# Output projection, router and embedding gate by blocks of 128 tokens, with the scale of the norm moved into logits and sigmoid

### What does this kernel compute?

```python
def chunk_gated_delta_rule(...):
    ...
    sol = lax.linalg.triangular_solve(lower, rhs, left_side=True, lower=True, unit_diagonal=True)
    u, w = sol[..., :dv], sol[..., dv:]
    qk = jnp.einsum('bhnid,bhnjd->bhnij', q, k) * decay
    q_in = q * jnp.exp(g)[..., None]
    k_out = k * jnp.exp(g[..., -1:] - g)[..., None]
    g_end = jnp.exp(g[..., -1])
    xs = tuple(jnp.moveaxis(t, 2, 0) for t in (q_in, k_out, u, w, qk, g_end))
    def step(state, inp):
        q_c, k_c, u_c, w_c, a_c, ge = inp
        v_new = u_c - jnp.einsum('bhcd,bhdv->bhcv', w_c, state)
        o = jnp.einsum('bhcd,bhdv->bhcv', q_c, state) + jnp.einsum('bhij,bhjv->bhiv', a_c, v_new)
        state = state * ge[..., None, None] + jnp.einsum('bhcd,bhcv->bhdv', k_c, v_new)
        return state, o
...
def hierarchical_moe(...):
    ...
    p_group = jax.nn.softmax((ht @ w_router_group).astype(jnp.float32), axis=-1)
    g_prob, g_idx = lax.top_k(p_group, 1)
    e_logits = (ht @ w_router_expert).astype(jnp.float32).reshape(t, MOE_GROUPS, MOE_EXPERTS_PER_GROUP)
    in_group = e_logits[jnp.arange(t), g_idx[:, 0]]
    p_exp = jax.nn.softmax(in_group, axis=-1)
    e_prob, e_local = lax.top_k(p_exp, MOE_TOP_K)
    e_prob = e_prob / jnp.sum(e_prob, axis=-1, keepdims=True)
    expert_idx = g_idx * MOE_EXPERTS_PER_GROUP + e_local
    expert_w = g_prob * e_prob
    return routed_experts(ht, expert_idx, expert_w, w_gate_up, w_down).reshape(b, s, d)
...
def reference(...):
    ...
    for i in range(DEPTH):
        j = i // N_MIXERS
        h = rms_norm(x, norm_mix_g[i])
        if i % N_MIXERS == 0:
            x = x + gated_deltanet(h, gdn_w_in[j], gdn_conv_w[j], gdn_a_log[j], gdn_dt_bias[j],
                                   gdn_norm_g[j], gdn_w_out[j])
        else:
            x = x + mla_attention(h, cos, sin, mla_w_in[j], mla_q_norm_g[j], mla_kv_norm_g[j],
                                  mla_w_q_up[j], mla_w_kv_up[j], mla_w_out[j])
        h = rms_norm(x, norm_ffn_g[i])
        x = x + hierarchical_moe(h, moe_router_group[i], moe_router_expert[i],
                                 moe_w_gate_up[i], moe_w_down[i])
        gate = jax.nn.sigmoid(rms_norm(x, norm_ple_g[i]) @ ple_w_gate[i])
        x = x + (p[i] @ ple_w_proj[i]) * gate
    return rms_norm(x, final_norm_g)
```

### Which lines change?

In the recurrent stage the product of the inverse with the decayed keys (`w_product`) is gone: each chunk now multiplies the keys with the state (`k_state`), VectorE forms the residual from it, and the inverse is applied to the residual. The causal mask is put on the decay by GpSimd ahead of its use, the z projection is kept in the output tile, and two copies of GpSimd are gone. The slots of the last head pair hold the output projection of heads 0 to 5 (`output_ahead`), added to the rows by VectorE.

```diff
+    OUT = (0, 1, 4, 6, 0, 1, 0, 1)
+    OUT_AFTER = (0, 0, 0, 0, 1, 2, 5, 6)
+    assert sum(FILL) == 2 * T * AHEAD
...
+                if it < LAST:
+                    sp.wait_ge(S["projected"], 6 * K_HEADS)
+                    load_early_rows(sp, g, 1, a["gdn_w_out"][0], S["ahead_in"], 0, AHEAD)
+            sp.wait_ge(S["ahead_product"], 2 * T)
+            load_early_rows(sp, g, 1, a["gdn_w_out"][0], early_in, AHEAD)
...
-                for i in range(2):
-                    wait(pe, "TT", 2 + 2 * NL, it, 2 * NL + i + 1)
-                    wait(pe, "k_beta", 2, it, i + 1)
-                    each(bank[2 + i], s.kbg[i], s.TT[i]).then_inc(S["w_product"], 1)
                 for c in range(T):
+                    if c > 0:
+                        for i in range(2):
+                            wait(pe, "state", 6, it, 2 * (c - 1) + i + 1)
+                            pe.matmul(bank[5 + 2 * i][:, 1, :], s.kT[:, c, :], s.S[i][:, :], start=True, stop=True)\
+                                .then_inc(S["k_state"], 1)
+                        for i in range(2):
+                            pe.matmul(bank[4 + 2 * i][:, c, :], s.S[i][:, :], s.qin[i][:, c, :], start=True, stop=False)
                     for i in range(2):
                         if c == 0:
-                            wait(pe, "w_neg", 2, it, i + 1)
+                            wait(pe, "TT", 2 + 2 * NL, it, 2 * NL + i + 1)
+                            rhs = s.vb[i]
                         else:
-                            wait(pe, "v_new", 8, it, 2 * (c - 1) + i + 1)
-                        last = pe.matmul(bank[2 + i][:, c, :], s.TT[i][:, c, :], s.vb[i][:, c, :], start=True, stop=c == 0)
-                        if c > 0:
-                            wait(pe, "state", 6, it, 2 * (c - 1) + i + 1)
-                            last = pe.matmul(bank[2 + i][:, c, :], s.W[i][:, c, :], s.S[i][:, :], start=False, stop=True)
-                        last.then_inc(S["v_product"], 1)
+                            wait(pe, "residual", 6, it, 2 * (c - 1) + i + 1)
+                            rhs = s.r[i]
+                        pe.matmul(bank[2 + i][:, c, :], s.TT[i][:, c, :], rhs[:, c, :], start=True, stop=True)\
+                            .then_inc(S["v_product"], 1)
+                    if c == 0:
+                        wait(pe, "q_in", 2, it, 2)
+                        wait(pe, "QKT", 2, it, 2)
+                        wait(pe, "k_out", 2, it, 2)
+                        wait(pe, "T", 2 * NL, it, 2 * NL)
                     for i in range(2):
-                        if c == 0:
-                            wait(pe, "q_in", 2, it, i + 1)
-                            wait(pe, "QKT", 2, it, i + 1)
-                            wait(pe, "k_out", 2, it, i + 1)
-                            wait(pe, "T", 2 * NL, it, 2 * (NL - 1) + i + 1)
-                        if c > 0:
-                            pe.matmul(bank[4 + 2 * i][:, c, :], s.S[i][:, :], s.qin[i][:, c, :], start=True, stop=False)
                         wait(pe, "v_new", 8, it, 2 * c + i + 1)
-                        pe.matmul(bank[4 + 2 * i][:, c, :], s.vn[i][:, c, :], s.QKT[i][:, c, :], start=c == 0, stop=True)\
-                            .then_inc(S["o"], 1)
                         if c < T - 1:
                             pe.matmul(bank[5 + 2 * i][:, 0, :], s.kout[i][:, c, :], s.vn[i][:, c, :], start=True, stop=True)\
                                 .then_inc(S["state_product"], 1)
+                    for i in range(2):
+                        pe.matmul(bank[4 + 2 * i][:, c, :], s.vn[i][:, c, :], s.QKT[i][:, c, :], start=c == 0, stop=True)\
+                            .then_inc(S["o"], 1)
...
+                    wait(dve, "exp_diff", 4, it, 3 + i)
+                    dve.tensor_tensor(s.A[i], s.E[i], cols(s.st[:, i, NBETA, :]), ALU.mult).then_inc(S["A_decay"], 1)
...
+                    for i in range(2):
+                        wait(dve, "k_state", 6, it, 2 * c + i + 1)
+                        wait(dve, "v_beta", 2, it, i + 1)
+                        dve.scalar_tensor_tensor(out=s.r[i][:, c + 1, :], in0=bank[5 + 2 * i][:, 1, :],
+                                                 scalar=s.st[:, i, NBEG, c + 1:c + 2], in1=s.vb[i][:, c + 1, :],
+                                                 op0=ALU.mult, op1=ALU.add).then_inc(S["residual"], 1)
...
+            def ahead(frm, to):
+                for o in range(frm, to):
+                    dve.wait_ge(S["ahead_product"], o + 1)
+                    xv = g.x[:, o // 2, 512 * (o % 2):512 * (o % 2) + 512]
+                    dve.tensor_tensor(xv, g.bank[OUT[o]][:, :], xv, ALU.add).then_inc(S["ahead_added"], 1)
...
-                act.activation(s.zn[i], bank[i], ACT.Silu).then_inc(S["z_next"], 1)
+                act.activation(oT[:, bass.ds(2 * n + i, 1)], bank[i].unsqueeze(1), ACT.Silu).then_inc(S["z_next"], 1)
```

```diff
+def stage_out_route(nc, g, m, a, layer, tag, w_dram, early, early_in, done, free_now, free_later):
+    NS = HEADS - EARLY - done
...
+            for dst, src in ((m.wr[:, :, 0:GROUPS], a["moe_router_group"]), (m.wr[:, :, GROUPS:], a["moe_router_expert"])):
+                sp.dma_start(dst, src[layer].rearrange("(p k) n -> p k n", k=KD)).then_inc(m.wr_in[layer], 16)
+            for i in free_now:
+                load_expert(sp, m, a, layer, i, i, m.loaded[layer][i])
+            for i, heads_used in free_later:
+                sp.wait_ge(*((used, heads_used) if heads_used else (mm, 2 * T)))
+                load_expert(sp, m, a, layer, i, i, m.loaded[layer][i])
+            sp.wait_ge(logits, T)
+            sp.wait_ge(squares, T)
+            load_expert(sp, m, a, layer, NBUF, EXPERTS - 1, m.loaded[layer][NBUF])
+            sp.wait_ge(m.rows_zeroed, 16 * K_HEADS)
...
+            def turn(t):
+                for h in range(2):
+                    pe.wait_ge(add, 2 * t + 2)
+                    for k in range(KD // 2):
+                        last = pe.transpose(g.bank[2 * t + h][:, k * P:(k + 1) * P],
+                                            by_place(g.x[:, t, :])[:, KD // 2 * h + k, :], g.ident[:, :])
+                    last.then_inc(tp, 1)
+            def route(t):
+                pe.wait_ge(ev, 2 * t + 2)
+                if t == 0:
+                    pe.wait_ge(m.wr_in[layer], 32)
+                for k in range(KD):
+                    last = pe.matmul(g.bank[0][:, t * N:(t + 1) * N], g.hT[:, k, t * P:(t + 1) * P], m.wr[:, k, :],
+                                     start=k == 0, stop=k == KD - 1)
+                last.then_inc(logits, 1)
+            heads = range(done, HEADS)
+            project(0, heads)
+            project(1, heads)
+            turn(0)
+            project(2, heads)
+            route(0)
+            turn(1)
+            project(3, heads[:-4])
+            route(1)
+            turn(2)
+            project(3, heads[-4:])
+            route(2)
+            turn(3)
+            route(3)
...
                 act.wait_ge(add, 2 * t + 2)
-                square_sums(act, g, t, g.hT[:, :, :].rearrange("p k s -> p (k s)"), squares)
+                to = (t + 1) % T
+                if t == T - 1:
+                    act.wait_ge(logits, 1)
+                act.activation(g.hT[:, :, to * P:(to + 1) * P], dealt(g.x[:, t, :]), ACT.Square,
+                               accum_out=g.ss[:, t:t + 1]).then_inc(squares, 1)
+            act.wait_ge(squares, T)
+            act.activation(g.lnss[:, :], g.ss[:, :], ACT.Ln, scale=1.0 / D, bias=g.eps[:, 0:1]).then_inc(rs, 1)
+            act.wait_ge(rs, 1)
+            act.activation(g.rstd[:, :], g.lnss[:, :], ACT.Exp, scale=-0.5).then_inc(rs, 1)
+            act.wait_ge(rs, 2)
+            act.wait_ge(mm, 2 * T)
+            for t in range(T):
+                act.activation(dealt(g.xn[:, t, :]), by_place(g.x[:, t, :]), ACT.Copy, scale=g.rstd[:, t:t + 1])
...
+            add_rows(0)
+            add_rows(1)
+            take(0)
+            add_rows(2)
+            take(1)
+            take(2)
+            add_rows(3)
+            take(3)
...
+            dve.wait_ge(logits, T)
+            done(dve.tensor_tensor(m.lg[:, :, :], g.bank[0][:, 0:T * N].rearrange("p (t n) -> p t n", t=T), bc(g.rstd, N), ALU.mult))
...
+            ranks = g.bank[1][:, 0:T * EXPERTS].rearrange("p (t e) -> p t e", t=T)
+            dve.tensor_tensor(m.rank[:, :, :], ranks, g.iota_e[:, :].unsqueeze(1).to_broadcast([P, T, EXPERTS]), ALU.add)\
+                .then_inc(vs, 1)
+            dve.tensor_scalar(m.tmp[:, :, :], ranks, float(SLOTS), FAR, ALU.is_ge, ALU.mult).then_inc(vs, 1)
+            count[0] += 2
+            done(dve.tensor_scalar(m.cnt_i[:, :], g.bank[1][:, T * EXPERTS:(T + 1) * EXPERTS], SLOTS - 1.0, None, ALU.add))
+            done(dve.tensor_tensor(m.at[:, :, :], m.rank[:, :, :], m.tmp[:, :, :], ALU.add))
+            for k in range(2):
+                done(dve.tensor_tensor(m.picked[:, :, :], m.at[:, :, :], m.oh[k][:, :, :], ALU.mult))
```

(155 more changed lines are left out.)

427 lines of the change are left out of this document (250 added, 177 removed).

### Where does the old version spend its time?

One profiled execution on the slowest core, in us unless ns is written; L12 is line 12 of the kernel. 1 busy time (PEld: TensorE's weight loads), 2 busy tenths in 40 slices (PEclk: granted clock), 3 DMA queues, 4 the chain that ended last, 5 costly groups with the idle time before them and its releaser, 6 DMA issues. The chain is left out here.

```text
span 2470.8 us, 45054 instructions
## 1 busy us (share of the span) xinstructions
PE 2028.3 (82%) x17415; PEld 1369.8 (55%) x17415; DVE 781.0 (32%) x1927; ACT 513.8 (21%) x1115; POOL 130.1 (5%) x159
## 2 busy tenths in 40 slices
PE   5999999995897677777766889999948687777677
PEld 3466665664644666666653445554447575666443
DVE  1455455663102422222212235550052122222122
ACT  4333323333102000000004223330020000000031
POOL 1221022222000000000001000000000000000010
PEclk8999999998798899998888999999979899888778
DMA  3722332310423599999994111105039999999731
GB/s 89 84 65 62 74 74 49 74 49 4 147 107 139 202 421 423 424 424 423 424 412 169 37 54 32 31 22 199 10 153 386 420 421 424 424 424 423 303 138 43
DMA packets 192796, 511.78 MB, mean 207 GB/s; under 512 B 67521, under 2 KB 134977, under 8 KB 175937
## 3 DMA queue, kind: packets, MB, share of 16 engines
q1 hardware_dynamic: 165632, 485.14, 52.2%
q10 hardware_dynamic: 24768, 16.94, 2.1%
q0 software_dynamic: 2304, 8.39, 1.0%
HBM read 485.60 MB, written 24.81 MB: 207 GB/s over the span
## 5 line engine op out<-in xcount | busy, mean ns | idle before, releaser
L499 PE MATMUL bank<-w_ring,big 128*32 128x128 f32 x8064 | 300.0, 311 | 171.7 <-DMA w_ring<-in_moe_w_down 159.2
L499 PEld LDWEIGHTS bank<-w_ring,big 128*32 128x32 f32 x8064 | 262.2, 125 | 224.7 <-DMA w_ring<-in_moe_w_down 144.8
L1669 PE MATMUL bank<-hT,w_ring 128*128 128x512 f32 x768 | 343.6, 598 | 0.0
L483 PE MATMUL bank<-big 128*128 128x128 f32 x2048 | 283.0, 296 | 31.7 <-DVE dest_now L432 31.7
L483 PEld LDWEIGHTS bank<-big 128*128 128x128 f32 x2048 | 259.7, 206 | 61.0 <-DVE dest_now L432 32.5
L555 DVE TENSOR_TENSOR um<-bank,half 128x128 f32<-128x128 f32 x128 | 37.3, 291 | 632.4 <-ACT sg L590 632.4
L1669 PEld LDWEIGHTS bank<-hT,w_ring 128*128 128x128 f32 x768 | 142.9, 191 | 160.7 <-issue 159.5
L1323 PE MATMUL bank<-w_ring,big 128*128 128x512 f32 x512 | 224.8, 602 | 6.9 <-PEq L1592 5.9
L516 PE MATMUL bank<-w_ring,hTe 128*32 128x256 f32 x2016 | 136.6, 389 | 46.4 <-DVE hTe L567 46.4
L1323 PEld LDWEIGHTS bank<-w_ring,big 128*128 128x128 f32 x512 | 98.8, 193 | 132.9 <-issue 132.9
L594 ACT ACTIVATE y<-bank 128x256 f32<-128x256 f32 x128 | 49.1, 383 | 439.0 <-PE bank L516 431.9
(11 more groups left out here) (306 smaller groups left out, 2403.8 us busy)
## 6 DMA issues: line engine op xcount, KB each, us to landing
w_ring<-in_moe_w_gate_up SPq DMA_DIRECT2D x127, 2048.0 KB, 23.8
w_ring<-in_moe_w_down SPq DMA_DIRECT2D x127, 1024.0 KB, 24.0
rows_out<-y ACTq DMA_DIRECT2D x516, 32.0 KB, 5.6
w_ring<-in_gdn_w_in SPq DMA_DIRECT2D x16, 1024.0 KB, 6.8
w_ring<-in_gdn_w_in SPq DMA_DIRECT2D x16, 512.0 KB, 4.8
w_ring<-in_ple_w_gate SPq DMA_DIRECT2D x2, 4096.0 KB, 12.2
w_ring<-in_gdn_w_out SPq DMA_DIRECT2D x12, 512.0 KB, 8.9
w_ring<-in_mla_w_out SPq DMA_DIRECT2D x12, 512.0 KB, 8.2
```

The lines of the kernel that those rows point to most:

```text
L483: last = pe.matmul(g.bank[k // 4][:, P * (k % 4):P * (k % 4 + 1)], dealt(g.xn[:, t, :])[:, k, :], m.sel[:, t, :], start=t == 0, stop=t == ...
L499: last = pe.matmul(g.bank[2 + j][32 * q:32 * q + 32, 0:P].rearrange("p (h c) -> p h c", h=2), m.xT[side][:, k, SLOTS * i:SLOTS * (i + 1)], ...
L1669: last = pe.matmul(g.bank[PROJ[tile]][:, :], weights(tile)[:, k, :], g.hT[:, k, :], start=k == 0, stop=k == KD - 1)
```

### What were the times without the change?

| | |
|---|---|
| time, median of 3 | 2480.61 us (2473.63 to 2480.99) |
| the profiled execution: time, span | 2472.57 us, 2470.8 us |
| mean granted clock of TensorE | 0.914 |
| busy: TensorE, its weight loads | 2028.3 us (82%), 1369.8 us |
| busy: VectorE, ScalarE, GpSimd | 781.0 us, 513.8 us, 130.1 us |
| moved by DMA | 511.78 MB, mean 207 GB/s |

### Faster or slower?

The kernel now needs 3.7% less time.

The changed kernel takes 2388.48 us (median of 4, 2383.88 to 2392.62), the kernel before 2480.8 us beside it. The ratio is 0.9632, 95% interval 0.9603 to 0.966: 92 us less.

What follows compares the result with a forecast made beforehand. TensorE was taken to bound the recurrent stage, weights the expert stages; gains count where TensorE leaves off between. Terms 13 + 3 + 57 + 17 + 18 = 108, taken as 105, forecast 2376 us, between 2345 and 2412.

Steps and rivals of the forecast that it cites:

- the hidden z projections with the shorter head pairs: Recurrent stage: shorter head pairs save about 13 us over the seven that fill, later z projections hide some 3 us more.
- the length of the expert stages: Expert stages, set by their weights (DMA share 0.99): five experts resident at the start, each stage keeps its length, starting earlier.
- The last head pair and the routing of layer 0: Last pair to first expert, layer 0: projection 113.00 to about 70 us, path behind it 59 to 34; 57 us saved.
- Layer 1: Output projection to experts in layer 1, no work ahead: 25 us less 8, so 17 us saved.
- The embedding gate: Embedding stage, first transpose to products: 35 us becomes about 21, plus 5 of turns inside; 9 us saved per layer, 18 in both.
- The deferred arithmetic: Routing arithmetic, about 15 us of VectorE, falls in the second turn of experts, where the buffers ahead absorb it.
- A head pair: Recurrent stage: 14 matmuls instead of 22 at 0.22 us, less some waiting: about 1.8 us saved a pair.
- the waiting in the longer chain: Head pairs: some waiting in the chain through both vector engines, taken off the matmul saving to give about 1.8 us a pair.
- Starting the z projections later: Recurrent stage: starting the z projections later was to hide some 3 us more.
- 13 + 3: Terms of the sum: 13 us from seven head pairs that fill, and 3 us from later z projections.

### Why was the prediction right, and where its terms were off?

The forecast was 2376 us, 105 us less; it came out at 2388 us, 92 us less. The main cause of the gain is that TensorE no longer stands still so long between the stages: from the last head pair to the first expert product of layer 0 it took 245.3 us before and 189.3 after, and the experts' stream of weights starts that much earlier. Three parts of the change were taken out one at a time. Without the six heads of output projection inside the last head pair the kernel took 36 us longer. With part of the routing arithmetic put back ahead of the experts it took 31 us longer, for two layers. With the old combine, norm and gate stages in place of the fused one it took 21 us longer. That makes 88 of 92 us, but each of the three is uncertain by about 10 us, and that they add up was not tested. The rest of the change brought savings and losses that nearly cancel.

That the total came within 13 us is in part luck. By the traces, the two steps that failed (the hidden z projections with the shorter head pairs, and the length of the expert stages) are 32 us off between them; the embedding gave 5.5 us more than forecast, and by the traces alone, where the changed kernel's run is its slowest, the gain would be 80 us and not 92.

Point by point:

- *The last head pair and the routing of layer 0 save 57 us.* They saved 56.0 us, but the forecast's own parts add up to 60: 43 for the projection from 113 to 70 us, less 8 for turns and logits in it, and 25 for the path behind it. The pair was to stay as long and came out 5 us longer, 78 us instead of 73; the projection with turns and logits took 77 us where the parts give 78; the path from its end to the first expert product took 34.4 us against 34 forecast and 59.2 before. So a slip of 3 us in the addition hid most of the pair's 5 us, and the hit is luck to that extent. The half clock was part of the price: with the slots empty, 20.2 us of idle time are followed by a stretch at a granted clock of 0.50, the lower of the two levels, 1.2 GHz; filled, the clock stands at 1.00 and 0.91 there. The Trainium skill, "TensorE: Matmul & The Clock Gate", "What's actually happening", names the same two states, slow after idle time and fast after sustained work; this trace agrees.
- *Layer 1 saves 17 us, 25 on the path less 8 for turns and logits.* It saved 18.2 us: 24.4 on the path less 6.2.
- *The embedding gate saves 9 us a layer.* It saved 13.0 and 10.5 us. In layer 0, 35.4 us ahead of the products became 19.9, where 21 were summed, and the turns among the products cost 2.6 us, where 5 were allowed: both parts of this term were too cautious. In layer 1, 32.8 us ahead of the products became 19.7.
- *The deferred arithmetic is absorbed by the experts.* Right: 15.8 us of VectorE cause one wait of 7.04 us there, and with them ahead of the experts in both layers the kernel took 31 us longer.
- *A head pair saves 1.8 us.* It saved 0.9: from one pair's last sum to the next it took 70.92 us before and 70.01 us after. The 79 us that the prediction gave a pair was a mistake of reading, a window cut by eye and taken for a pair; the sum did not use it. The saving of eight products at 0.22 us is all of the 1.8, so the waiting in the longer chain, which the prediction named, was put at nothing. Each chunk behind the first now goes TensorE, VectorE, TensorE, ScalarE, TensorE, VectorE, and takes 2.7 us for ten products, where ten took 2.26 us. That is a reading of the traces; no run put the old chain back.
- *Starting the z projections later hides 3 us.* This step failed, and its sign was wrong: the first pair began its filled slots at 102.15 us instead of 90.74. The prediction looked at TensorE's order alone. The change also put the z activations last on ScalarE, behind the decay, where the kernel before had them ahead of it, and so TensorE waited 8.87 us for a bank. With only these activations moved ahead of the decay the kernel took 9 us less. Even so, from the projection's first product to the work behind it, it took 53.3 us against 53.6 before, so the 3 us did not appear. The size varies from run to run: other kernels with the same order waited 5.8 to 7.5 us.
- *Each expert stage keeps its length.* This step failed too, by 9.5 us in the two layers (+5.8 and +3.7). The products kept their time to 2 to 3 us (1.6 more in layer 0, 3.2 less in layer 1); the drain behind them did not. The change issues 4 MB of gate weights beside the last expert, ahead of the last row stores, and the stage ends when these stores have landed. From the last expert's product with the selector to the next work of TensorE it took 7.5 and 8.8 us before, 11.7 and 15.7 us after. With the weights fetched one stage later it took 8.7 and 7.7 us, and the kernel 10 us less.

So 13 + 3 of the forecast's sum became a loss of 6.7 us, the expert stages added 9.5 us where nothing was forecast, the embedding gave 5.5 us more, and the others came out within 1.2 us. These figures compare two traces 80.1 us apart; the other 12 us between 80 and 92 lie in no stretch that can be named.

What the prediction did not separate: of the shortening behind the output projection (24.8 us in layer 0), 15.9 us are the deferred arithmetic alone. The other 9 us go with rows turned unscaled and a shorter chain for the places of the rows, and 6 us of turns and logits moved into the projection are to be set against them. Going by blocks of 128 tokens shows no gain there: with all blocks projected first, the stretch is 2.2 us shorter in layer 0 and 3.7 us in layer 1. How much unscaled turning, the scale in the logits or the scale in the sigmoid is worth by itself was not tried.

### What carries over to other kernels?

In this kernel an idle stretch of TensorE cost more than its length, because the work behind it ran slow: leaving 20.2 us idle cost 36 us. Independent products are well placed in such a stretch. When a reordering is judged, follow the order of every engine, not only of the one that bounds: here two activations placed last on a ScalarE that is busy 21% of the time cost about 9 us. And a prefetch is not free because its data are needed later: ask which small transfer, whose landing ends a stage, it will share the DMA engines with. Here that cost about 10 us.

### What did the runs show of the hardware?

- A bulk load of 4 MB made small transfers issued beside it take two to four times as long to land. The last stores of layer 0, 32 KB each, land in 1.5 us (median) in the kernel before, 2.0 us with the load moved one stage later, and 5.8 us beside it. The eight row gathers of layer 0 land in 5.5 us without and 12.9 us with it, though the queues that issue them are different ones. The Trainium skill, "DMA: Bandwidth & Descriptors", "Issuing engines are not separate DMA queues", says that transfers issued by different engines run on the same 16 DMA engines and interleave; these landings agree.
- A chunk of ten products at 0.22 us each, with a dependent chain through two VectorE steps and one of ScalarE, ran at 2.7 us although two heads were interleaved. With one step of each in the chain it ran at 2.26 us, nearly the 2.2 us of the products themselves.
